# Attention core: one new score beside one old head on TensorE, and reads, maxima and low parts alternated on VectorE

**Trace summary.** The page is one execution under the profiler, slowest core; times in us unless marked ns, Lnnn a source line. Parts: engine busy times, 40 slices in busy tenths (PEclk is TensorE's granted clock), DMA queues, the critical chain, the costliest instruction groups (busy, mean ns, idle before and its releaser), DMA issues. The chain is left out here.

```text
span 3763.7 us, 50380 instructions
## 1 busy us (share of the span) xinstructions
PE 3595.0 (96%) x17260; PEld 3060.1 (81%) x17260; DVE 2147.1 (57%) x3425; ACT 1415.9 (38%) x2561; POOL 1926.4 (51%) x1466
## 2 busy tenths in 40 slices
PE   7988999999989989999999998999999999899999
PEld 5746899898989989897888775888878888568887
DVE  5875499785799977765332636533253332554330
ACT  2342455574333334344332434322232222443222
POOL 0453477445778867764554432555445544025454
PEclk9999999999999999999999998999999999789999
DMA  4202254467999988952233210223322233012223
GB/s 182 73 17 84 97 167 161 145 220 257 366 365 402 387 311 341 349 204 89 95 96 98 99 58 28 95 95 96 99 84 96 99 94 130 12 35 95 100 91 94
DMA packets 170409, 565.16 MB, mean 150 GB/s; under 512 B 15121, under 2 KB 55185, under 8 KB 152756
## 3 DMA queue, kind: packets, MB, share of 16 engines
q1 hardware_dynamic: 151860, 429.52, 33.4%
q0 software_dynamic: 18432, 134.23, 9.0%
HBM read 516.23 MB, written 47.45 MB: 150 GB/s over the span
## 5 line engine op out<-in xcount | busy, mean ns | idle before, releaser
L294 POOL TENSOR_TENSOR weight_low<-weight_ring,weight_high 128x512 fp32r<-128x512 f32 x1264 | 1733.6, 1394 | 1691.8 <-ACT weight_high L266 1440.9
L308 PE MATMUL banks<-normed_high,weight_high 128*128 128x512 f32 (+1 forms) x2528 | 950.3, 376 | 27.6 <-DVE normed_low L917 8.8
L309 PE MATMUL banks<-normed_low,weight_high 128*128 128x512 f32 (+1 forms) x2528 | 939.9, 372 | 0.0
L266 ACT ACTIVATE weight_high<-weight_ring 128x512 fp32r<-128x512 f32 x632 | 398.5, 630 | 1352.2 <-PE banks L315 1290.2
L315 PE MATMUL banks<-normed_high,weight_low 128*128 128x512 f32 (+1 forms) x2528 | 573.9, 368 | 8.5 <-POOL weight_low L294 8.2
L308 PEld LDWEIGHTS banks<-normed_high,weight_high 128*128 128x128 f32 x2528 | 484.3, 192 | 98.4 <-issue 25.0
L309 PEld LDWEIGHTS banks<-normed_low,weight_high 128*128 128x128 f32 x2528 | 483.8, 191 | 61.4 <-issue 2.3
L315 PEld LDWEIGHTS banks<-normed_high,weight_low 128*128 128x128 f32 x2528 | 461.9, 188 | 71.0 <-POOL weight_low L294 12.0
L268 ACT ACTIVATE weight_high<-weight_ring 128x512 fp32r<-128x512 f32 (+1 forms) x632 | 389.4, 616 | 87.1 <-PE banks L315 78.1
L2094 DVE TENSOR_TENSOR square<-square,banks 128x512 f32<-128x512 f32 x88 | 60.5, 688 | 402.0 <-PE banks L315 398.9
L308 PE MATMUL banks<-parked_high,weight_high 128*128 128x384 f32 x768 | 258.6, 337 | 21.8 <-DVE parked_low L1628 17.9
(11 more groups left out here) (373 smaller groups left out, 5556.9 us busy)
## 6 DMA issues: line engine op xcount, KB each, us to landing
weight_ring<-in_experts SPq DMA_DIRECT2D x256, 512.0 KB, 6.7
weight_ring<-in_ffn_gate SPq DMA_DIRECT2D x88, 512.0 KB, 3.2
weight_ring<-in_ffn_up SPq DMA_DIRECT2D x88, 512.0 KB, 3.2
weight_ring<-in_ffn_down SPq DMA_DIRECT2D x64, 512.0 KB, 3.5
expert_gates<-spread_space SPq DMA_DIRECT2D x6, 4096.0 KB, 13.3
parked_space<-expert_gates SPq DMA_DIRECT2D x24, 768.0 KB, 10.1
parked_space<-parked_activations SPq DMA_DIRECT2D x20, 768.0 KB, 12.4
weight_ring<-in_a_w_in SPq DMA_DIRECT2D x28, 512.0 KB, 3.2
```

The source lines that it names most:

```text
L266: m.nc.scalar.activation(m.w_hi[:, s % PARTS, 0:HALF], m.ring[:, s, 0:HALF], ACT.Copy).then_inc(m.half_high, 1)
L294: m.nc.gpsimd.tensor_tensor(m.w_lo[:, s % PARTS, at], m.ring[:, s, at], m.w_hi[:, s % PARTS, at].bitcast(FP), ALU.subtract).then_inc(done, 1)
L308: m.nc.tensor.matmul(out, w_hi, hi(c), start=(first and c == 0), stop=False)
L309: m.nc.tensor.matmul(out, w_hi, lo(c), start=False, stop=False)
```

**Old kernel.**

| | before |
|---|---|
| median of 3 runs | 3754.13 us (3749.26 to 3757.56) |
| profiled execution: its own time | 3765.82 us |
| profiled execution: span | 3763.7 us |
| mean granted TensorE clock | 0.972 |
| TensorE matmul busy | 3595.0 us (96%) |
| VectorE busy | 2147.1 us (57%) |
| ScalarE busy | 1415.9 us (38%) |
| first and last transpose of the dilated attention (line 2499) | 3237.8 and 3352.9 us |
| first and last transpose of the mLSTM layer's attention | 2304.7 and 2325.2 us |

**Computes.**

```python
def memory_cross_attention(q_mem, mem_n, w_mem_kv, q_gain, k_gain):
    ...
    s = jnp.einsum('bshe,bmhe->bhsm', q.astype(jnp.float32), k.astype(jnp.float32)) * ATTN_SCALE
    p = jax.nn.softmax(s, axis=-1)
    out = jnp.einsum('bhsm,bmhe->bshe', p, v.astype(jnp.float32))

def dilated_group_attention(q, k, v, bias_table, window, dilation):
    ...
    s = jnp.einsum('brnqhe,brnkhe->brnhqk', qb, kk) * ATTN_SCALE + bias
    s = jnp.where(allowed[:, None], s, NEG_INF)
    mx = jnp.max(s, axis=-1, keepdims=True)
    p = jnp.exp(s - mx)
    den = jnp.sum(p, axis=-1)
    out = jnp.einsum('brnhqk,brnkhe->brnqhe', p, vv) / jnp.moveaxis(den, 3, 4)[..., None]
    lse = mx[..., 0] + jnp.log(den)
    ...

def dilated_mixer(...):
    ...
    alpha = jax.nn.softmax(jnp.stack(lses, axis=2), axis=2)
    h_d = (outs * alpha[..., None]).reshape(B, S, DIL_WIDTH)
```

**Modification.** TensorE takes one new score and one old head (its transposes, and the product of the head before it) in turn. VectorE, in the same steps, reads a score, takes the maximum of the head read before it, and takes a low part at every second old head; the weighing of unit i-1 moves from behind the reads to the middle step. The last head's maximum of a unit stays behind the steps, with the maxima over bunch members and the negation, and each maximum has a wait of its own. No instruction that computes is added or dropped.

```diff
@@ -2501,12 +2501,13 @@
                 ins.then_inc(turned.sem, 1)
 
             for i in range(-1, U + 2):
-                for new in members(i + 1):
-                    score(new)
-                for old in members(i - 2):
-                    turn(old)
-                    if old:
-                        product(old - 1)
+                for new, old in beside(i + 1, i - 2):
+                    if new is not None:
+                        score(new)
+                    if old is not None:
+                        turn(old)
+                        if old:
+                            product(old - 1)
             product(N - 1)
 
         @block.vector
@@ -2527,19 +2528,23 @@
                                                          op0=ALU.mult, op1=ALU.add)
                 ins.then_inc(s_read.sem, 1)
 
+            def own_top(i, g):
+                k = g - at[i]
+                dve.wait_ge(s_read.sem, s_read.base + g + 1)
+                return nc.vector.reduce_max(top[:, i % 4, k:k + 1], scores(g), AX)
+
             def tops(i):
                 tp, ng = top[:, i % 4, :], negtop[:, i % 4, :]
                 bunch = units[i][1]
                 n, G = len(bunch), own(bunch)
-                dve.wait_ge(s_read.sem, s_read.base + at[i + 1])
-                for k in range(n):
-                    ins = nc.vector.reduce_max(tp[:, k:k + 1], scores(at[i] + k), AX)
-                order.step(dve, ins)
+                order.step(dve, own_top(i, at[i + 1] - 1))
                 for k in range(G, n, G):
                     order.step(dve, nc.vector.tensor_tensor(tp[:, 0:G], tp[:, 0:G], tp[:, k:k + G], ALU.max))
                 nc.vector.tensor_scalar(ng[:, 0:G], tp[:, 0:G], -1.0, None, ALU.mult).then_inc(top_ready.sem, 1)
 
             def weigh(i):
+                if not 0 <= i < U:
+                    return
                 dn, iv = den[:, i % 4, :], inv[:, i % 4, :]
                 bunch = units[i][1]
                 n, G = len(bunch), own(bunch)
@@ -2560,14 +2565,19 @@
                   .then_inc(v_read.sem, 1)
 
             for i in range(-1, U + 2):
-                for new in members(i + 1):
-                    read(new)
-                if 0 <= i - 1 < U:
+                steps = list(beside(i + 1, i - 2))
+                for k, (new, old) in enumerate(steps):
+                    if new is not None:
+                        read(new)
+                        if new > at[i + 1]:
+                            own_top(i + 1, new - 1)
+                    if old and old % 2 and old > 1:
+                        low(old // 2 - 1)
+                    if k == len(steps) // 2:
+                        weigh(i - 1)
+                if not steps:
                     weigh(i - 1)
-                for old in members(i - 2):
-                    if old % 2 and old > 1:
-                        low(old // 2 - 1)
-                if i + 1 < U:
+                if 0 <= i + 1 < U:
                     tops(i + 1)
             low(N // 2 - 1)
```

**Predicted.** In the dilated attention TensorE, busy 105.81 us of 128, and VectorE were taken to wait in turns, leaving TensorE 22.2 us idle. 9 + 4 - 4 + 1 = 10 us off 3754 gives 3744 us, range 3728 to 3760.

**Effect.** Change in run time: +1.6%.

| | before | after |
|---|---|---|
| median | 3755.85 us (4 runs) | 3818.94 us (4 runs, 3809.63 to 3833.9) |
| ratio to before, 95% interval | | 1.0158 (1.0134 to 1.0182) |
| profiled execution: time, span | 3765.82, 3763.7 us | 3833.9, 3831.8 us |
| mean granted TensorE clock | 0.972 | 0.953 |
| dilated attention, first to last transpose | 3237.8 to 3352.9: 115.1 us | 3259.2 to 3421.0: 161.8 us |

The kernel is slower by 63.1 us. The two stretches grew by 46.7 and 16.3 us, 63.0 us together, in the profiled executions. These two executions lie 68.1 us apart (3833.9 - 3765.82), so some 5 us of their difference lie outside the two stretches.

What follows compares the result with a forecast made beforehand.

Steps and rivals of the forecast that it cites:

- TensorE's lumps of idle time: Dilated attention: 22.2 us of TensorE idle time, one lump a unit while VectorE does six maxima; 9 us would go.
- The fill at the start and the unit ends: Dilated attention: idle time that stays, some 5 us at the start and 8 us for twelve unit ends and the middles.
- Fewer lumps: Dilated attention: less slow clock after TensorE's waits gives 4 us, by six product matmuls at 1.54 against 0.87 us.
- drains: Dilated attention: 64 scores issued singly between other matmuls lose some 0.06 us each, 4 us by estimate.
- The mLSTM layer's attention: The other short stretch, eight-unit memory attention, some 25 us long: expected to gain about 1 us.
- The strongest way to the other side: Dilated attention: small gaps at every head deny TensorE its full clock; stretch grows 10 to 20 us, kernel 3767 us.
- the two engines took turns: Dilated attention: TensorE waits 2.79 us during VectorE's six maxima, and VectorE in turn waited 41.0 us for ScalarE's high parts.

**Why the prediction was wrong.**

The main cause of the measured outcome, 63 us more: with one score at a time, each score leaves 64 of the array's 128 rows empty for its whole length. Before, two neighbouring heads' scores, on opposite halves, ran together. So the scores keep TensorE busy for 76.1 us of the dilated stretch instead of 31.9, and the granted clock stands at 0.50 almost throughout (mean 0.56 against 0.77), which makes transposes and products longer as well: all of TensorE's work beside the scores went from 76.9 to 95.6 us busy. Against these 44.2 and 18.7 us stand 20.9 us less idle time; the stretch from first score to last product grew by the rest, 42 us.

It is shown from both sides. With the rows of the scores widened to 128 in the changed kernel, and its order kept, the dilated stretch from first to last transpose took 95.9 us instead of 161.8 (clock 0.97 instead of 0.56). With TensorE taking two scores and then two old heads it took 98.0 us, and with these same twos put on one half of the array 138.5 us (clock 0.83 and 0.64). With TensorE's order alone put back the kernel took 3763.93 us, ratio 1.0009 (0.9986 to 1.0033) to before.

Of the two, lost overlap and slow clock, the clock weighs more. The kernel with rows widened to 128 overlaps no scores either, and its stretch of 95.9 us was still shorter than the 115.1 us of before. It has fewer changes of matmul shape; even 0.15 us more for each of its 64 scores, an estimate of what these are worth at full clock, would leave it at some 106 us. A step of one 256-wide score, two transposes and a product took 2.82 us after the change, at half clock. Put together from full-clock pieces it would be about 1.58 us, and 1.27 us a head with two scores together (estimates: 0.63 us for a score or a pair of scores, 0.37 for transposes, 0.58 for a product, from the kernel with two scores and then two old heads). So a step lost 1.55 us. Lost overlap is 0.31 us of that counted at full clock, and 0.58 counted at half clock, where a head took 2.24 us with two scores together ((3264.53 - 3260.05) / 2); the rest, 1.24 or 0.97 us, is the clock.

Where the empty rows stand counts too. With the order of before and every score on the lower rows, the scores come in runs of several; there the mean clock was 0.75, against 0.77 before, and the stretch took 123.4 us.

The steps of the prediction, one by one:

- TensorE's lumps of idle time, 22 us, would shrink by 9 us. The direction held and the size was too small: idle time fell from 24.2 to 3.3 us of the stretch. The fill at the start and the unit ends cost far less than the 13 us allowed. That TensorE was slow and seldom had to wait is only part of it: at a clock of 0.97, with the scores' rows widened, 8.2 us of idle time were left.
- Fewer lumps would give back slow clock, 4 us. This failed, and it is the step that turned the sign. It took the idle time before a slow matmul for the cause of the slow clock. After the change TensorE is busy 136.00 us of 136 (3264 to 3400 us) at 0.50. The profile of before held the warning, which was read only as a price: a slice that was busy 4.00 us of 4 at 0.50.
- A single score would lose 0.06 us in drains, 4 us in all. This is the mis-sized term, and no row stood behind its 0.06 us. The scores cost 76.1 - 31.9 = 44.2 us more over 64 scores, 0.69 us each, part of it clock. At one and the same half clock a single 256-wide score took 1.15 us, as much as two neighbours together; standing alone rather than in a row of four on one half was 0.22 us of that (1.15 against 0.93 us). The profile of before had the sign: 40 matmuls of 610 ns were 24.4 us of work in 11.1 us of busy time.
- The mLSTM layer's attention would gain 1 us. It lost 16.3 (20.5 to 36.8 us), most of it by the same cause; its clock was 0.50 from 2304 to 2351 us. About 3 us of it come with VectorE's new order: with TensorE's order put back this stretch still took 23.7 us, and TensorE waited 16.1 us there for weighed rows, against 5.0 before.
- The strongest way to the other side was small gaps at every head that keep the clock low, with 3767 us. The clock did stay low, but without gaps, and the price was five times as large.
- That the two engines took turns was right, and there is a gain in undoing it: with TensorE's scores kept in pairs and VectorE as changed the kernel took 3742.46 us, ratio 0.9954 (0.9931 to 0.9977), and TensorE's idle time was 9.2 us instead of 24.2. That this time is close to the forecast 3744 us is chance: it is 18 us below the 3760.61 us measured beside it, where the forecast was a gain of 10.

The Trainium skill, page "TensorE: Matmul & The Clock Gate", "Part 3: Packing small matmuls — row/col tiling", says that matmuls with different row groups run concurrently in the array. The trace agrees: eight score matmuls in 2.08 us on alternating halves and in 3.78 us on one.

The same page of the Trainium skill, in "Part 1: The HAM clock gate (the "warmup" mystery)", has activity release the throttle, with full clock as the state of a busy engine. Read by the profile's busy time this does not hold here: TensorE was busy 136.00 us of 136 at 0.50, and the measurement decides.

What stays open: the split between overlap and clock is an estimate from steps of one size. Where the boundary lies between an order that keeps the clock at half and one that does not is also open; with two scores in turn it too stood at half for about 30 us, from 3235 to 3265 us. And the kernels with other rows also multiply other numbers; that the numbers play no part was not tried.

**What to carry to other kernels.**

Before reordering matmuls, compare count times mean with busy time in their group: where busy is far smaller, they run over each other, and the order that keeps them adjacent is worth money. Some overlap is there without neighbours on opposite halves (24.4 us busy for 28.4 us with one score at a time, against 11.1 for 24.4 before), so it takes a large difference. Interleave such work by whole pairs on opposite halves of the array, not one by one. A TensorE that is busy in every slice is not at its full clock for that; read the granted clock beside it. Where it is low without idle time, look for matmuls that leave rows empty: here, filling the scores' rows took it from 0.56 to 0.97.

**What the runs showed of the hardware that was not expected.**

- TensorE, without a gap, stayed at 0.50 for 136 us while one of its three kinds of matmuls used 64 rows. 6.3 us after the last of these started, four product matmuls took 0.65 us instead of 1.12, though a product's weights fill only half of the columns (128x64).
- The same order of TensorE's instructions ran at a mean clock of 0.97 with scores over 128 rows and of 0.56 with scores over 64.
- A 256-wide score of two matmuls over all 128 rows took 3286.11 - 3285.57 = 0.54 us at full clock, and a pair over 64 rows each, four matmuls, 3282.57 - 3281.94 = 0.63 us.
- At full clock too a score alone took as long as two neighbours on opposite halves, 0.70 us each (3291.64 and 3290.70 us, with TensorE's order put back).
